# Latent attention: probabilities transposed in 32x32 blocks on VectorE and moved across partitions by SBUF-to-SBUF transfers

**Trace summary.** One profiled execution on the slowest core, in us unless ns is written; L12 is line 12 of the kernel. 1 busy time (PEld: TensorE's weight loads), 2 busy tenths in 40 slices (PEclk: granted clock), 3 DMA queues, 4 the chain that ended last, 5 costly groups with the idle time before them and its releaser, 6 DMA issues. The chain is left out here.

```text
span 6858.2 us, 134396 instructions
## 1 busy us (share of the span) xinstructions
PE 5904.8 (86%) x57404; PEld 3759.6 (55%) x57404; DVE 2970.3 (43%) x5806; ACT 2017.4 (29%) x4032; POOL 631.3 (9%) x650
## 2 busy tenths in 40 slices
PE   6999995898496599998989999689849867999989
PEld 1444445887264366665434444378836534666644
DVE  0233334444564455554313333344455553555533
ACT  0111112332253244453111111133314423545521
POOL 0000003332100000000000000043320000000000
PEclk9999997999698799999999999899979977999999
DMA  7211113222201100001341111222221010000033
GB/s 261 71 50 52 49 47 97 75 80 64 86 13 36 41 10 10 11 11 68 137 141 48 57 46 49 75 81 84 78 84 37 22 42 23 11 11 10 10 126 116
DMA packets 346311, 414.94 MB, mean 61 GB/s; under 512 B 103638, under 2 KB 276694, under 8 KB 344718
## 3 DMA queue, kind: packets, MB, share of 16 engines
q1 hardware_dynamic: 321424, 336.72, 15.2%
q0 software_dynamic: 15504, 60.96, 2.8%
q10 hardware_dynamic: 8816, 8.96, 0.4%
HBM read 263.23 MB, written 143.33 MB: 59 GB/s over the span
## 5 line engine op out<-in xcount | busy, mean ns | idle before, releaser
L585 PE MATMUL a_ps_p<-a_w,a_hT 128*128 128x512 f32 (+1 forms) x3808 | 1604.4, 582 | 0.6 <-DVE a_hT L439 0.6
L585 PEld LDWEIGHTS a_ps_p<-a_w,a_hT 128*128 128x128 f32 x3808 | 721.0, 190 | 846.2 <-issue 819.0
L2203 PE MATMUL t_ps_s<-l_kT_all,t_qT 96*128 96x512 f32 (+1 forms) x1920 | 858.3, 562 | 26.6 <-DMA t_qT<-mla_q 15.7
L2141 DVE TENSOR_REDUCE t_part<-t_ps_s 128x1 f32<-128x1536 f32 (+1 forms) x384 | 516.1, 1357 | 332.6 <-PE t_ps_s L2203 332.6
L2113 ACT ACTIVATE t_probs<-t_ps_s,t_top 128x1024 f32<-128x1024 f32 (+1 forms) x576 | 511.7, 897 | 247.7 <-DVE t_top L2146 247.7
L2214 PEld LDWEIGHTS t_ps_t<-t_ident,t_probs 128*128 128x128 f32 x3456 | 401.3, 141 | 239.8 <-issue 227.9
L397 ACT ACTIVATE a_proj<-a_ps_p 128x512 f32<-128x512 f32 (+1 forms) x238 | 139.4, 586 | 1319.4 <-PE a_ps_p L585 1312.8
L2214 PE MATMUL t_ps_t<-t_ident,t_probs 128*128 128x128 f32 x3456 | 521.0, 278 | 1.1 <-DVE t_probsT L2151 0.7
L2522 PE MATMUL e_ps_y<-e_w,e_mT 128*128 128x512 f32 x1088 | 475.9, 596 | 13.8 <-DMA e_w<-w_out 13.8
L2119 ACT ACTIVATE t_probsT<-t_ps_t 128x512 f32<-128x512 f32 x480 | 286.4, 597 | 611.3 <-PE t_ps_t L2214 611.3
L2226 PE MATMUL t_ps_o<-t_probsT,l_v_all 128*64 128x128 f32 x6912 | 462.3, 278 | 0.0
(11 more groups left out here) (287 smaller groups left out, 7955.1 us busy)
## 6 DMA issues: line engine op xcount, KB each, us to landing
s_feat<-conv_rwkv SPq DMA_DIRECT2D x68, 704.0 KB, 5.1
m_w<-w_mod SPq DMA_DIRECT2D x12, 2048.0 KB, 8.0
a_w<-w_in SPq DMA_DIRECT2D x12, 2048.0 KB, 18.6
conv_rwkv<-a_cv SPq DMA_DIRECT2D x34, 640.0 KB, 3.0
feat_attn<-a_fT SPq DMA_DIRECT2D x34, 576.0 KB, 3.5
a_x<-stream SPq DMA_DIRECT2D x34, 512.0 KB, 3.7
e_x<-stream POOLq DMA_DIRECT2D x34, 512.0 KB, 6.1
e_mix<-mix_tok SPq DMA_DIRECT2D x34, 512.0 KB, 5.4
```

The lines of the kernel that those rows point to most:

```text
L585: mm = nc.tensor.matmul(ps_p[c % 4][:, 0:hi - lo], hT[:, k, :], w[:, k, lo:hi], start=(k == 0), stop=(k == KD - 1))
L2141: nc.vector.tensor_reduce(part[:, e, c:c + 1], ps_s[:, lo:hi], AX, ALU.max)
L2203: mm = nc.tensor.matmul(ps_s[:, lo:hi], qT[:, t % 2, 2 * hp + e, :], keys.kT[:, 2 * hp + e, lo:hi], start=True, stop=True)
```

**Starting point.**

- time, median of 3: 6847.76 us (6847.01 to 6857.33)
- span of the profiled execution: 6858.2 us
- TensorE matmul busy over the span: 5904.8 us (86%)
- VectorE busy: 2970.3 us (43%)
- ScalarE busy: 2017.4 us (29%)
- 2800 to 2900 us, inside the stage: TensorE / VectorE / ScalarE busy: 100.00 / 55.13 / 50.66 us
- the same stretch: granted TensorE clock, DMA share, DMA rate: 1.00, 0.04, 11 GB/s
- highest DMA rate in any fortieth of the span: 261 GB/s, DMA engines 7 tenths busy

**Computes.**

```python
def blocked_attention(q, k, v, scale):
    ...
    def one(qi):
        s = jnp.einsum('bqhd,bkhd->bhqk', qi, k).astype(jnp.float32) * scale
        p = jax.nn.softmax(s, -1).astype(v.dtype)
        return jnp.einsum('bhqk,bkhd->bqhd', p, v)
...
    o_m = blocked_attention(qm, jnp.concatenate([kc, km], 1), jnp.concatenate([vc, vm], 1), MLA_SCALE)
```

**Patch.** The transposes on TensorE and the copies of their results go. VectorE transposes the 32x32 blocks of the probabilities inside their own partitions (four instructions for a pair, 1152 columns each), and the sync queue then issues 16 transfers for a pair, from each group of 32 partitions to each other, of 32 rows of 4608 bytes. The value product of pair i - 2 now follows the scores of pair i, where it was i - 1. The score PSUM becomes a ring of three slots of 1024 columns with one bank for the last 256 columns. ScalarE takes over the copy `lift`. The probabilities before the transpose are kept for one pair, the blocks and the transposed probabilities for two.

In the diff, G is 4 groups of BLK = 32 partitions, RING is 3, n_pieces is 3 and per_shuffle is 16 transfers times 16.

```diff
-        probs = sb("t_probs", [P, 2, 2, n_keys])
-        probsT = sb("t_probsT", [P, 2, n_tiles, P])
+        probs = sb("t_probs", [P, 2, n_keys])
+        blocks = sb("t_blocks", [P, 2, G, 2, n_tiles, BLK])
+        probsT = sb("t_probsT", [P, 2, G, 2, n_tiles, BLK])
...
-        ps_s = mem.enter_context(nc.psum_tensor("t_ps_s", [P, 5 * CHUNK], F32))
-        ps_t = [mem.enter_context(nc.psum_tensor(f"t_ps_t{e}", [P, 4, P], F32)) for e in range(2)]
+        ps_s = mem.enter_context(nc.psum_tensor("t_ps_s", [P, RING, 2 * CHUNK], F32))
+        ps_r = mem.enter_context(nc.psum_tensor("t_ps_r", [P, CHUNK], F32))
...
+        def scores_of(u, c):
+            lo, hi = pieces[c]
+            return ps_r[:, 0:hi - lo] if c == 2 else ps_s[:, (2 * u + c) % RING, 0:hi - lo]
...
             @block.sync
...
+                def shuffle(i):
+                    p = i % 2
+                    sp.wait_ge(block_done, 4 * i + 4)
+                    if i > 1:
+                        sp.wait_ge(value_done, i - 1)
+                    for g in range(G):
+                        for r in range(G):
+                            sp.dma_start(probsT[BLK * r:BLK * r + BLK, p, g, :, :, :],
+                                         blocks[BLK * g:BLK * g + BLK, p, r, :, :, :]).then_inc(probsT_in[p], 16)
...
             @block.scalar
...
                 def exp(i, e):
                     u = 2 * i + e
+                    if i > 0:
+                        act.wait_ge(block_done, 4 * (i - 1) + 2 * e + 2)
                     act.wait_ge(max_done, u + 1)
...
-                def move(j, g, e):
...
+                def lift(j):
+                    act.wait_ge(value_done, j + 1)
+                    nc.scalar.activation(oT[:, :], ps_o[:, 0, 0:P], ACT.Copy).then_inc(o_moved, 1)
...
             @block.vector
...
+                    for c in range(n_pieces):
+                        dve.wait_ge(score_done, u * n_pieces + c + 1)
+                        nc.vector.tensor_reduce(part[:, e, c:c + 1], scores_of(u, c), AX, ALU.max)
...
-                def move(j, g, e):
...
+                def turn(i, e, k):
+                    lo, hi = parts[k]
+                    dve.wait_ge(exp_done, n_pieces * (2 * i + e) + 2 + k)
+                    if i > 1 and e == 0 and k == 0:
+                        dve.wait_ge(probsT_in[i % 2], per_shuffle * (i // 2))
+                    nc.vector.transpose(blocks[:, i % 2, :, e, lo:hi, :].rearrange("p r j q -> p j r q"),
+                                        probs[:, e, lo * P:hi * P].rearrange("p (j r q) -> p j r q", r=G, q=BLK)).then_inc(block_done, 1)
...
+                for i in range(n_pairs + 3):
+                    j, o = i - 1, i - 3
+                    front, mid = i < n_pairs, 0 <= j < n_pairs
+                    if mid:
+                        turn(j, 1, 0)
+                    if front:
+                        maximum(i, 0)
+                    if mid:
+                        turn(j, 1, 1)
+                        invert(j)
+                    if o >= 0:
+                        normalise(o)
+                    if front:
+                        maximum(i, 1)
+                        turn(i, 0, 0)
+                        turn(i, 0, 1)
...
             @block.tensor
...
+                    if c == 2 and u > 0:
+                        pe.wait_ge(exp_done, n_pieces * u)
+                    if c < 2 and 2 * u + c >= RING:
+                        w = 2 * u + c - RING
+                        pe.wait_ge(exp_done, n_pieces * (w // 2) + w % 2 + 1)
...
-                def turn(j, g, e):
...
-                        tr = nc.tensor.transpose(ps_t[e][:, n, :], probs[:, j % 2, e, k * P:(k + 1) * P], ident[:, :])
...
+                def multiply(j):
                     t, hp = pairs[j]
...
+                    p = j % 2
+                    pe.wait_ge(probsT_in[p], per_shuffle * (j // 2 + 1))
...
                         for e in range(2):
...
+                            mm = nc.tensor.matmul(ps_o[HD * e:HD * e + HD, 0, 0:P].rearrange("p (g q) -> p g q", g=G), keys.v[:, k, 2 * hp + e, 0:HD],
+                                                  probsT[:, p, :, e, k, :], start=(k == 0), stop=(k == n_tiles - 1))
...
+                for i in range(n_pairs + 3):
+                    j, o = i - 2, i - 3
                     front, mid = i < n_pairs, 0 <= j < n_pairs
                     if front:
                         score(i, 0, 0)
...
                     if o >= 0:
                         back(o)
+                    if front:
+                        score(i, 0, 1)
+                        score(i, 0, 2)
+                        for c in range(n_pieces):
+                            score(i, 1, c)
                     if mid:
...
+                        multiply(j)
```

More of the change, by code:

```diff
@@ L2050, in phase_latent_attention @@
     n_tiles = n_keys // P
-    chunks = [(c, min(c + CHUNK, n_keys)) for c in range(0, n_keys, CHUNK)]
+    HP = N_MLA // 2
+    BLK = 32
+    G = P // BLK
+    RING = 3
     pieces = [(0, 1024), (1024, 2048), (2048, n_keys)]
[L2054 to L2057, removed]
+    n_pieces = len(pieces)
+    parts = [(0, n_tiles // 2), (n_tiles // 2, n_tiles)]
     pairs = [(t, hp) for t in range(NQ) for hp in range(HP)]
     n_pairs = len(pairs)
+    per_shuffle = G * G * 16
     with ExitStack() as mem:
@@ L2064, in phase_latent_attention @@
         qT = sb("t_qT", [MLA_D, 2, N_MLA, P])
-        part = sb("t_part", [P, 2, 2])
+        part = sb("t_part", [P, 2, n_pieces])
         top = sb("t_top", [P, 2])
-        psum_of = sb("t_sums", [P, 2, 2, 3])
+        psum_of = sb("t_sums", [P, 2, 2, n_pieces])
         total = sb("t_total", [P, 2])
-        rsum = sb("t_rsum", [P, 2, 2])
-        probs = sb("t_probs", [P, 2, 2, n_keys])
-        probsT = sb("t_probsT", [P, 2, n_tiles, P])
+        rsum = sb("t_rsum", [P, 4, 2])
+        probs = sb("t_probs", [P, 2, n_keys])
+        blocks = sb("t_blocks", [P, 2, G, 2, n_tiles, BLK])
+        probsT = sb("t_probsT", [P, 2, G, 2, n_tiles, BLK])
         oT = sb("t_oT", [P, P])
         out = sb("t_out", [P, 2, N_MLA, HD])
-        ps_s = mem.enter_context(nc.psum_tensor("t_ps_s", [P, 5 * CHUNK], F32))
-        ps_t = [mem.enter_context(nc.psum_tensor(f"t_ps_t{e}", [P, 4, P], F32)) for e in range(2)]
+        ps_s = mem.enter_context(nc.psum_tensor("t_ps_s", [P, RING, 2 * CHUNK], F32))
+        ps_r = mem.enter_context(nc.psum_tensor("t_ps_r", [P, CHUNK], F32))
         ps_o = mem.enter_context(nc.psum_tensor("t_ps_o", [P, 2, 2 * P], F32))
@@ L2079, in phase_latent_attention @@
         out_sent = [core.sem(f"t_out{p}_sent") for p in range(2)]
-        score_done, max_done, exp_done = (core.sem(f"t_{n}") for n in ("score_done", "max_done", "exp_done"))
-        turn_done = [core.sem(f"t_turn{e}_done") for e in range(2)]
-        turn_moved = [core.sem(f"t_turn{e}_moved") for e in range(2)]
+        score_done, max_done, exp_done, block_done = (core.sem(f"t_{n}") for n in ("score_done", "max_done", "exp_done", "block_done"))
+        probsT_in = [core.sem(f"t_probsT{p}_in") for p in range(2)]
         value_done, o_moved, back_done, out_done = (core.sem(f"t_{n}") for n in ("value_done", "o_moved", "back_done", "out_done"))
+        def scores_of(u, c):
+            lo, hi = pieces[c]
+            return ps_r[:, 0:hi - lo] if c == 2 else ps_s[:, (2 * u + c) % RING, 0:hi - lo]
         with nc.Block() as block:
@@ L2087, in _, with load_q @@
             def _(sp):
[L2088 to L2092, removed]
+                def load_q(t):
                     row = CTX + t * P
@@ L2095, in _ @@
                         .then_inc(q_in[t % 2], 16)
+                def shuffle(i):
[7 more added lines that the diff above has]
+                                         blocks[BLK * g:BLK * g + BLK, p, r, :, :, :]).then_inc(probsT_in[p], 16)
+                load_q(0)
+                sp.dma_start(ident[:, :], d["ident"]).then_inc(ident_in, 16)
+                load_q(1)
+                for i, (t, hp) in enumerate(pairs):
+                    if hp == 0 and 0 < t < NQ - 1:
+                        sp.wait_ge(score_done, t * N_MLA * n_pieces)
+                        load_q(t + 1)
+                    shuffle(i)
             @block.gpsimd
@@ L2110, in exp @@
                     u = 2 * i + e
+                    if i > 0:
+                        act.wait_ge(block_done, 4 * (i - 1) + 2 * e + 2)
                     act.wait_ge(max_done, u + 1)
                     for c, (lo, hi) in enumerate(pieces):
-                        nc.scalar.activation(probs[:, i % 2, e, lo:hi], ps_s[:, lo:hi], ACT.Exp, bias=top[:, e:e + 1],
+                        nc.scalar.activation(probs[:, e, lo:hi], scores_of(u, c), ACT.Exp, bias=top[:, e:e + 1],
                                              accum_out=psum_of[:, i % 2, e, c:c + 1]).then_inc(exp_done, 1)
-                def move(j, g, e):
[L2117 to L2126, removed]
+                def lift(j):
```

(71 more changed lines are left out.)

**Effect.** Change in run time: -4.6%.

| | before | after |
|---|---|---|
| time, median | 6851.32 us (6847.01 to 6857.33, 4 runs) | 6531.7 us (6526.36 to 6536.81, 4 runs) |
| ratio, 95% interval | | 0.9537 (0.9523 to 0.955) |
| span of the profiled execution | 6858.2 us | 6535.2 us |
| 2800 to 2900 us: TensorE / VectorE / ScalarE busy | 100.00 / 55.13 / 50.66 us | 91.75 / 83.75 / 41.07 us |
| the same stretch: TensorE clock, DMA share, DMA rate | 1.00, 0.04, 11 GB/s | 1.00, 0.83, 188 GB/s |

The kernel became 320 us faster. In the steady part of the stage the granted clock is 1.00 of full speed (2.4 GHz) before and after, so the clock has no part in the gain.

What follows compares the result with a forecast made beforehand. TensorE was taken to bound the stage; afterwards TensorE and VectorE, both near 12 us, make about 13.5 us a pair instead of 16.97. 96 pairs save 333 us, less some 40 us: about 290 us, hence 6560 us, range 6450 to 6860.

Steps and rivals of the forecast that it cites:

- TensorE bounds the stage before: Steady part of the stage before the change: TensorE always busy, no notable idle before matmuls, 16.97 us a pair.
- The transposes cost 5.3 us a pair, so 11.6 us are left: TensorE, each pair: removing 36 transposes takes away 5.3 us and leaves 11.6 us of work.
- A block transpose of 1152 float32 columns takes 1.36 us on VectorE: VectorE, four a pair: each assumed to cost the same as a row maximum of 1152 columns, 5.4 us a pair.
- The orders of the engines hook into each other for 1.0 to 2.5 us a pair: TensorE and VectorE, each near 12 us: waits on each other's fixed orders bring a pair to about 13.5 us.
- VectorE was forecast as nearly even with TensorE: VectorE, each pair: 5.4 us of transposes, 5.5 us of maxima and 0.9 us of small operations, 11.8 us.
- The transfers are hidden: SBUF-to-SBUF transfers, each pair: 9.9 us to issue 16, and 2.36 MB in 13.5 us needs 175 GB/s; both hidden.
- more than a pair's time of slack: Transfers ahead of the value product: over a pair's time to spare, as the product runs two pairs behind.
- Filling and draining cost 40 us: Stage ends: filling and draining a deeper pipeline twice takes some 40 us off the 333 us saved.
- The strongest way to a slower kernel: Transfers touching 32 partitions at each end reach half of 261 GB/s: 18 us a pair, about 6980 us; slower overall 0.17.

**Why the prediction was right.**

The kernel takes 6531.7 us where 6560 us were forecast, 0.9537 of before (0.9523 to 0.955). The main cause is the 36 transposes of a pair of heads that TensorE no longer does. Its fixed order of instructions sets the stage's end, and a pair fell from 16.97 to 13.42 us, 341 us over 96 pairs. Putting 36 transposes a pair back on TensorE, with all the rest of the change in place, added 3.9 us to the pair and took the kernel to 6896.6 us, 1.0052 of before. So the rest of the change brings no net gain. TensorE's other work in a pair did shrink by 0.2 us, as the product now runs in one piece (4.07 us in place of 4.54) and the scores take a little longer (8.21 in place of 7.94), but a new wait of 1.03 us came with the new order.

**TensorE bounds the stage before.** Right. It was busy 100.00 of 100 us there, and from 2500 to 2900 us no wait stood before its matmuls.

**The transposes cost 5.3 us a pair, so 11.6 us are left.** The mechanism is right, the size is off. TensorE's work in a pair measured 13.42 - 1.03 = 12.39 us, so the change took 4.6 us away, not 5.3. The 5.3 us came from the group's busy time, 229.7 us over 43 pairs, and busy times overlap: scores, transposes and product add up to 801.6 us in the 716 us that the stage fills of that stretch. The spacing of starts is the better price: in the kernel before the 36 transposes of a pair took 4.38 us by it, and put back in one run 4.03 us, 112 ns each.

**A block transpose of 1152 float32 columns takes 1.36 us on VectorE.** Right: 1355 ns. That it would cost what a row maximum of as many columns costs was an assumption, and it held. With 512 columns it took 699 ns, so the step between the two lengths is 1.03 ns a column; the maxima of 768 and 1536 columns before, 957 and 1757 ns, give 1.04. The Trainium skill, "Vector Engine (DVE) Microarchitecture Reference", section 3.8, says that the transposing front end sustains one element per cycle per lane. A cost of one steady step a column is compatible with that, but two lengths can't show that the step is steady, and no run here shows the engine's cycle.

**The orders of the engines hook into each other for 1.0 to 2.5 us a pair.** Right in kind, and at the low end of the size: 1.03 us, the wait of a second piece of scores for the first exponential of the unit (one head of the pair) before. It comes once a pair. (That exponential was priced at 0.9 us, a mean over two sizes; over its 1024 columns it takes 1.11 us.) The forecast of 13.5 us, with 11.6 us of work, leaves 1.9 us for this; measured were 12.39 and 1.03 us, which make 13.42. The two errors, of 0.8 and 0.9 us, cancel, and that is luck. VectorE was forecast as nearly even with TensorE. Its maxima are on the chain, since the exponential needs them, but its transposes are not: with them cut to 512 columns the pair stayed at 13.42 us and the kernel took 6528.6 us.

**The transfers are hidden.** Right: with all of them left out the pair still took 13.42 us and the kernel 6518.8 us. The reason given for it, more than a pair's time of slack, was wrong. The distance from a pair's last block transpose to its product is 15.8 us (2805.96 to 2821.80), and issuing 16 transfers (11 us to the last issue) and landing the last one (3.0 us) use up nearly all of it. About 2 us are left. The price of this showed when half of the product was moved some 3 us forward to fill TensorE's wait of 1.03 us. It then waited 0.7 us a pair for transfers (up to 1.4), and the kernel took 6590.2 us where 6435 to 6480 were expected. The same order without transfers took 6498.2 us.

**Filling and draining cost 40 us.** Right in kind, about twice too high. The two stages together became 319.6 us shorter, where 96 pairs at 3.55 us make 341, so 21 us were given back. The 19 us by which that is less than forecast are most of the 28 us between forecast and result; the pair's 0.08 us make the other 8. The end of the stage grew by 14.5 us in the first layer and 12.7 in the second, with 20 us of waits for the last transfers in both. TensorE's clock fell there too, to 0.77 from 3009 to 3039 us, where it had been 1.00 before the change.

**The strongest way to a slower kernel, transfers at half of the highest rate before, 131 GB/s.** It did not come. The stage moved 188 GB/s with the DMA engines busy at 0.83, and 217 GB/s at 0.93 while a pair's transfers were under way (2808 to 2817 us). The Trainium skill, "SBUF — State Buffer", section "Door 1: The DMA port swizzle", says that partitions 0 to 31 reach 8 of 16 ports, with about 218 GB/s as the limit. The 217 GB/s measured here lie close to that, and a little later other transfers, most of them loads of weights, moved 408 GB/s through the same DMA engines (3048 to 3062 us, share 1.02). No run here varied the partitions, so the agreement is not proof of the cause.

**What to carry to other kernels.**

Where one engine's order is full, the work taken from it is worth its time, and an engine busy for 84% beside it need not matter. Price the work by the spacing of starts, not by busy times that overlap. Transfers that stand in for it are free only as long as the time to issue and move all of them and to land the last fits between the producer's last instruction and the consumer's first. Count that in microseconds, not in steps of the pipeline. Before an instruction is moved forward to fill a wait, look at what it consumes and what it splits. Here half a product filled a wait of 1.03 us. The split itself gave back 0.8 us of that, as it took 0.4 us of TensorE's time and put a 0.44 us wait elsewhere, and the new wait for data of 0.7 us turned the rest into a loss of 58 us.

**What the runs showed of the hardware.**

- The sync queue issued the 32-partition transfers of 147 KB at a median of 592 ns each, the shortest 507 and the longest 1752 ns. The 16 of one pair took about 10 to 11 us from the first issue to the last, so one queue was occupied for most of a pair's 13.42 us. The DMA engines were about as full in that time: 0.93 busy at 217 GB/s from 2808 to 2817 us, and 0.94 at 217 GB/s from 3010 to 3030 us, where the last pairs' transfers ran without a gap.
- SBUF-to-SBUF traffic of about 188 GB/s changed nothing on the engines. With it and at 13 GB/s a score matmul showed a mean of 605 ns, a row maximum over 1024 columns 1222 and 1223 ns, a block transpose 1355 ns.
- Float32 transposes on TensorE came 112 ns apart in a run of 36 (4.03 us), at the full granted clock, while the profile shows 272 ns for each. A price from the durations would be more than twice too high.
